# The second half's scaling for the second layer's projections, three tiles later and in pairs

### What is the reference?

```python
def first_block(x, p, ...):
    ...
    ple_gate = jax.nn.sigmoid(rms_norm(x, g_ple[i]) @ w_ple_gate[i])
    x = x + ple_gate * (p[i] @ w_ple_proj[i])
    return x

def rms_norm_2(x, g):
    xf = x.astype(jnp.float32)
    y = xf * lax.rsqrt(jnp.mean(xf * xf, axis=-1, keepdims=True) + RMS_EPS)
    return (y * g.astype(jnp.float32)).astype(x.dtype)

def hybrid_layer(x, norm_g, w_in, ...):
    h = rms_norm_2(x, norm_g)
    proj = h @ w_in
    (q, kc, vc, ks, vs, kw, vw, gl, g_nsa, rwkv_in, g_rwkv) = _split(proj, IN_SIZES)
    ...
```

### Which lines change?

The scaling of the second half's eight tiles was spread over the steps 4 to 11 of the first half's `in2`, one in each step. It now stands in the steps 7 to 10, two in each. Step 7 is the last `kv2` tile, the steps 8 to 10 are value tiles. The sum, the root and the reciprocal stay in step 4. The casts and lowerings of the scaled tiles move with them, since they go by the same table.

```diff
         normed_at["mlp", 0, t + 10] = (1, "g_pre_mlp", (t,))
         residual_at["mlp", 1, t + 1] = (0, "g_post_mlp", (t,))
         normed_at["mlp", 1, t + 10] = (0, "g_ple", (t,))
-        normed_at["in2", 0, t + 4] = (1, "norm_g_2", (t,))
+    for i in range(4):
+        normed_at["in2", 0, 7 + i] = (1, "norm_g_2", (2 * i, 2 * i + 1))
```

### What does the profiler show before the change?

One profiled execution on the slowest core, in us unless ns is written; L12 is line 12 of the kernel. 1 busy time (PEld: TensorE's weight loads), 2 busy tenths in 40 slices (PEclk: granted clock), 3 DMA queues, 4 the chain that ended last, 5 costly groups with the idle time before them and its releaser, 6 DMA issues.

```text
span 2674.8 us, 43733 instructions
## 1 busy us (share of the span) xinstructions
PE 2610.0 (98%) x18144; PEld 2063.6 (77%) x18144; DVE 1441.5 (54%) x2302; ACT 1058.7 (40%) x1940; POOL 394.9 (15%) x349
## 2 busy tenths in 40 slices
PE   8999999999999999999999999999999999999998
PEld 6887777778778888888888777866776777788877
DVE  8655443435776333364333576365567655655754
ACT  3242233323355432354234444334444545334531
POOL 3211111100000000000000000021112100446654
PEclk9999999999999999999999999999999999999999
DMA  4101111134422222222223222631111242100032
GB/s 172 71 32 45 35 52 67 64 134 158 152 84 95 95 95 95 95 95 95 95 95 111 79 79 95 254 142 48 45 48 48 88 174 90 65 19 19 19 127 95
DMA packets 46244, 238.36 MB, mean 89 GB/s; under 512 B 4448, under 2 KB 4576, under 8 KB 24672
## 3 DMA queue, kind: packets, MB, share of 16 engines
q1 hardware_dynamic: 38128, 209.35, 21.9%
q10 hardware_dynamic: 7920, 26.22, 2.5%
HBM read 205.40 MB, written 30.15 MB: 88 GB/s over the span
## 4 chain that ended last, share of the span: by engine, by line
PE 85%; DVE 7%; ACT 3%; issue 3%; POOL 1%; DMA 0%; DVEq 0%; SPq 0%; ACTq 0%; POOLq 0%
PE ps L373 60%; PE ps L2716 4%; PE ps L1591 2%; PE ps L1637 2%; PE ps L1617 2%; PE ps L1518 2%; PE ps L527 2%; PE ps L553 1%; PE ps L1520 1%; PE ps L1519 1%; PE ps L542 1%; PE ps L2634 1%; PE ps L1653 1%; ACT parts L329 1%; DVE parts L352 1%
## 5 line engine op out<-in xcount | busy, mean ns | idle before, releaser
L373 PE MATMUL ps<-parts,parts 128*128 128x512 f32 (+2 forms) x7896 | 1804.1, 389 | 19.0 <-DVE parts L722 9.3
L373 PEld LDWEIGHTS ps<-parts,parts 128*128 128x128 f32 x7896 | 1445.1, 189 | 368.3 <-issue 41.5
L352 DVE TENSOR_TENSOR parts<-ring,parts 128x1024 fp32r<-128x1024 f32 x240 | 296.0, 1236 | 215.9 <-ACT parts L329 210.1
L329 ACT CAST parts<-ring 128x1024 fp32r<-128x1024 f32 x243 | 252.8, 1044 | 193.2 <-PE ps L373 142.5
L352 POOL TENSOR_TENSOR parts<-ring,parts 128x1024 fp32r<-128x1024 f32 x62 | 152.3, 2458 | 460.5 <-DVE parts L329 460.5
L1998 POOL TENSOR_TENSOR phase_data<-phase_data,stream 128x512 f32<-128x512 f32 x12 | 17.5, 1459 | 1226.5 <-PE ps L1528 1226.5
L785 DVE TENSOR_TENSOR_SCAN stream<-stream 128x513 f32<-128x513 f32 (+3 forms) x96 | 94.0, 979 | 175.8 <-ACT stream L655 175.5
L1217 DVE TENSOR_TENSOR parts<-phase_data,parts 128x512 fp32r<-128x512 f32 (+1 forms) x110 | 77.1, 701 | 194.3 <-ACT parts L1146 170.0
L1716 ACT ACTIVATE stream<-stream,phase_data 128x640 f32<-128x640 f32 (+7 forms) x128 | 93.5, 732 | 85.2 <-DVE phase_data L1922 84.6
L1284 DVE TENSOR_TENSOR phase_data<-phase_data,ps 128x512 f32<-128x512 f32 x48 | 33.0, 688 | 118.9 <-PE ps L373 118.9
L1143 ACT ACTIVATE phase_data<-ps 128x512 f32<-128x512 f32 x64 | 38.3, 598 | 144.5 <-PE ps L373 144.1
(11 more groups left out here) (344 smaller groups left out, 3040.7 us busy)
## 6 DMA issues: line engine op xcount, KB each, us to landing
ring<-in_weights SPq DMA_DIRECT2D x158, 1024.0 KB, 4.9
raw_keep<-phase_scratch SPq DMA_DIRECT2D x21, 256.0 KB, 2.1
normed<-gates_keep ACTq DMA_DIRECT2D x1, 4096.0 KB, 13.7
stream<-in_xT ACTq DMA_DIRECT2D x2, 2048.0 KB, 9.0
h_keep<-parts SPq DMA_DIRECT2D x1, 4096.0 KB, 17.7
x_keep<-stream ACTq DMA_DIRECT2D x1, 4096.0 KB, 15.9
parts<-h_keep SPq DMA_DIRECT2D x1, 4096.0 KB, 13.6
out_T<-stream SPq DMA_DIRECT2D x16, 256.0 KB, 2.1
```

The lines of the kernel that those rows point to most:

```text
L329: cast(self.hi(p), self.whole(p)).then_inc(self.k.hi_ready, 1)
L352: g.tensor_tensor(self.lo(p), self.whole(p), self.hi(p).bitcast(F32), ALU.subtract).then_inc(self.k.lo_ready, 1)
L373: last = pe.matmul(out, a, b, start=i == 0 and a is ah and b is bh, stop=i == len(pairs) - 1 and a is al)
```

### How fast was the old version?

| | |
|---|---|
| time, median of 3 runs | 2678.32 us (2677.92 to 2678.68) |
| the profiled execution's own time | 2676.67 us |
| its span | 2674.8 us |
| mean granted TensorE clock | 0.993 |
| PE busy | 2610.0 us (98%) |
| VectorE (DVE) busy | 1441.5 us (54%) |
| ScalarE (ACT) busy | 1058.7 us (40%) |
| chain that ended last | PE 85%, DVE 7%, ACT 3%, issue 3% |

### Did it help?

The edit hardly moved the run time (-0.25%).

| | before | changed |
|---|---|---|
| time, median | 2676.88 us (2675.08 to 2678.74) | 2670.35 us (2669.04 to 2672.36) |
| the profiled execution's own time | 2676.67 us | 2670.35 us |
| its span | 2674.8 us | 2668.5 us |
| mean granted TensorE clock | 0.993 | 0.996 |
| PE busy | 2610.0 us | 2606.2 us |

The ratio is 0.9975, with a 95% interval from 0.9965 to 0.9985: 6.5 us less. Both medians are over nine executions; the three behind the 2678.32 us that the prediction started from are among those of before.

A forecast was written before the change was run, and what follows sets the result against it. TensorE was taken to bound the kernel save for one 4.79 us hole before the value tiles. From 2678.32 us, -4.8 (idle) - 2.0 (clock) + 0.2 (crowding) = -6.6 us gave 2671.7 us, range 2670.4 to 2674.4.

The forecast's parts named there:

- The third piece was late through order, not through its data: Before the value tiles: scalings delay the third weight piece; moved, it is ready near 1661.5 and the idle 4.79 us goes.
- The clock's 2.0 us: First 5.10 us of value tiles after the hole: granted clock returns from 0.60, saving 2.0 us.
- The crowding, priced at 0.2 us: Scalings crowd into steps 7 to 10; second half's input and next weight piece come close to their use, costing 0.2 us.
- The margin of 0.4 us at the weight piece: At the second half's start: next weight piece ready near 1682.0 us against a need at 1682.4.
- The saving: Whole kernel: 4.8 us of idle time and 2.0 of clock won, 0.2 given back, so 6.6 us less.
- The starting term of the sum: Time of the kernel before that the forecast started from: 2678.32 us, median of three executions.
- the range around it: Whole kernel: 2670.4 to 2674.4 us around the forecast of 2671.7 us.
- The strongest other side: Second half's start: crowded ScalarE and VectorE deliver some 5 us late, TensorE idles, clock falls, about 2679 us; slower 0.02.

The follow-up runs named there:

- six in pairs: The changed kernel with its paired scalings in steps 4 to 7 in place of 7 to 10: 2680.24 us, ratio 1.0008 to before.
- the three kernels without idle time at this place: Before with 21 unused matmuls ahead of the first value tile, 2674.45 us; the changed kernel, 2671.46 us; the changed kernel with the same matmuls, 2675.50 us.
- the three with it: The kernel before, 2677.99 us; the changed kernel with two scalings back in steps 5 and 6, 2676.56 us; with its pairs in steps 4 to 7, 2680.24 us.

### Why was the prediction right on the change and wrong in its starting time and range?

The main cause, outright: in the kernel before, TensorE stood idle for 4.79 us ahead of the value tiles and then ran 5.10 us at a granted clock of 0.60. The change takes the scalings out from between the lowerings of the three weight pieces that the value tiles need, so both losses vanish: in two profiled executions 6.9 us were won between 1663 and 1676 us of the span (in the first, 4.95 us of hole and 1.93 us of slow matmuls, from start to start), 0.3 to 0.5 us were given back, and the time fell from 2676.88 to 2670.35 us, by 6.5 us (ratio 0.9975, 0.9965 to 0.9985).

**The third piece was late through order, not through its data: right.** The pieces are half blocks of weights that ScalarE casts and VectorE lowers before TensorE may use them. VectorE and ScalarE work their steps in order, and each scaling, its cast and its lowering stood between two pieces, one step being about 4 us. The changed kernel lowers the third piece by 1662.34 instead of 1669.11 us (forecast: near 1661.5), 2.6 us before TensorE starts on the value tiles. The length of the hole follows the number of scalings ahead of that piece: none gives 0, two give 2.39 us, three 4.79, six in pairs 6.77. The Trainium skill, "TensorE: Matmul & The Clock Gate", section "Architectural detail: the array is 16× 32×32, not 1× 128×128", says that ScalarE and VectorE take their queues strictly in order; the traces agree, as the third piece's cast moved from 1666.80 to 1660.04 us with the weight loads left as they were.

**The clock's 2.0 us: right, and it is an effect of the idle time.** In the kernel before, 21 matmuls that nobody reads, put into the hole, held the granted clock at 1.00 (2.4 GHz) where it had been 0.60, a mix with 1.2 GHz. That kernel won 1.9 us by 1676 us, though it does 4.95 us more work, and measured 2674.45 against 2677.99 us (ratio 0.9987, 0.9978 to 0.9996). The Trainium skill, "TensorE: Matmul & The Clock Gate", section "What's actually happening", says that the clock follows how busy TensorE has lately been; the two kernels agree with it, 0.60 behind the idle 4.79 us and 1.00 behind the filled ones.

**The crowding, priced at 0.2 us: small as forecast, but 0.3 to 0.5 us.** The forecast had the eight scaled tiles, moved into four steps, ready near 1679 us for a use at 1681.7, and the next weight piece near 1682.0 for a use at 1682.4. The weight load that one of these steps waits for ended near 1669.2 us (the DMA share was 0.93 in the half microsecond up to 1669.0, 0.40 up to 1669.5 and 0.00 behind it), and the cast behind it began at 1669.89. The last scaled tile was ready at 1680.50 and used at 1682.16 us; the weight piece was ready at 1682.95, and TensorE, which could have gone on about 1682.85, took it up at 1683.09. Of these delays 0.6 us are none of the change, since this trace already ran 0.6 us late at 1663 us. The margin of 0.4 us at the weight piece was overdrawn, by a wait of 0.07 us in one profile and 0.22 us in the other, while the scaled tiles kept 1.7 us. It would not have borne more: with the eight scalings begun at the same step, one in each and four left to the last, 3.3 us were given back and the time was 2673.24 us.

**The saving: right. The starting term of the sum and the range around it: the step that failed.** The forecast was 6.6 us less, and 6.5 were measured (6.45 once more). That it is so near is partly luck, since the interval of the ratio alone is 4.0 to 9.4 us. But I subtracted it from 2678.32 us, a median of three executions, as if that number were exact. The median of before over nine was 2676.88 us, 1.4 us lower. The changed kernel's 2670.35 us therefore lies 1.35 us under the 2671.7 forecast, and 0.05 us under the range's low end of 2670.4. The range gave 1.3 us below the forecast and 2.7 above; it covered errors of the mechanism (a lost clock part, a late second half) and hardly those of the base. The three times of before lay within 0.8 us of each other, but single executions of that kernel ranged from 2675.08 to 2681.28 us over 59. In later sets before took 2677.99 us (31 executions) and 2677.91 us (19), and the changed kernel 2671.46 us (10), inside the range: both kernels were 1.0 to 1.1 us quicker in the first sets of nine. Against the later medians of before the 2678.32 us were only 0.3 to 0.4 us too high. What makes a whole set quicker stays open.

**Why the base moves:** the clock falls in other places too, for a time that differs from execution to execution. Here is one stretch of the span in the kernel before, and then in two executions of the changed kernel, whose work there is some 6 to 7 us ahead:

```profile
1786.00:1812.00 26.00, 24.08 (x134) 16.63 (x134) 10.29 (x35) 8.98 (x29) 2.33 (x2) 0.80 0.38 142
```

```profile
1786.00:1812.00 26.00, 21.78 (x142) 14.85 (x141) 12.95 (x42) 13.40 (x39) 3.00 (x2) 0.93 0.49 182
```

```profile
1786.00:1812.00 26.00, 23.21 (x133) 16.13 (x134) 12.48 (x42) 13.36 (x39) 3.00 (x2) 0.80 0.49 182
```

The granted clock stands behind the length and the five busy times with their counts: 0.80, 0.93 and 0.80, so one kernel has both. The times go with the clock of the whole run too: the nine executions of the changed kernel took 2669.8 us on average at a mean granted 0.996 (four), 2671.0 at 0.995 (three) and 2671.7 at 0.994 (two). That such stretches make up the whole of the spread isn't shown.

**The strongest other side, that the crowded engines would be 5 us late at the second half's start, did not come.** The risk was real all the same: with four scalings left to the last step TensorE idled 2.17 us there in four waits, though the clock stayed at 1.00.

### What carries over to other kernels?

When TensorE waits for a prepared operand, look at what stands ahead of that preparation in the programs of the preparing engines. Work that is wanted only later can be moved behind it, until it meets its own deadline; here the last scaled tile came 1.7 us before its use, and the next weight piece a little too late. Price an idle gap of TensorE with the slow matmuls behind it, here 4.8 + 1.9 us. Don't count on half of a gap to be worth half: with the idle time cut from 4.79 to 2.39 us the profiled execution won 2.7 of the 6.9 us, and the median 1.4 of 6.5. Check the clock's row. And a forecast of a quarter of a percent needs a range that holds the wander of the starting time too.

### What did the runs show of the hardware?

- With two scalings left between the pieces TensorE idled 2.39 us, and the clock still fell: 0.87 was granted over the 5.10 us from 1669.30. The time, 2676.56 us against 2677.99 before (ratio 0.9998, 0.9988 to 1.0007), isn't clear of that of before.
- A kernel can be faster by doing more: 21 unused matmuls in the gap took the time from 2677.99 to 2674.45 us.
- The hole may go with a wider spread. In the sets beside the experiments the three kernels without idle time at this place ranged over 2.0 to 2.6 us (2673.96 to 2675.97, 2670.09 to 2672.68, 2673.95 to 2676.49; ten executions each), the three with it over 4.1 to 6.7 us (2675.99 to 2681.28 in 31 executions, 2673.30 to 2680.04 and 2677.74 to 2681.84 in ten each). But in the first sets of nine the changed kernel ranged over 3.3 us and the kernel before over 3.7, so this is a hint and not shown.
